# Expert up weights in one transfer per block, and a fourth expert with two groups

**Profile.** The page is one execution under the profiler, slowest core; times in us unless marked ns, Lnnn a source line. Parts: engine busy times, 40 slices in busy tenths (PEclk is TensorE's granted clock), DMA queues, the critical chain, the costliest instruction groups (busy, mean ns, idle before and its releaser), DMA issues.

```text
span 1293.6 us, 29466 instructions
## 1 busy us (share of the span) xinstructions
PE 1251.1 (97%) x13303; PEld 732.9 (57%) x13303; DVE 382.4 (30%) x484; ACT 246.3 (19%) x328; POOL 23.0 (2%) x38
## 2 busy tenths in 40 slices
PE   9999999999999999999999999999799999999775
PEld 6998888888999833453433643453243453355222
DVE  4777644444667520111120111002012002011102
ACT  5654543333573300000000000000000000000001
POOL 3000000000100000000000000000000000000000
PEclk9999999999999999999999999999999999999998
DMA  9842745523746899999999999999999999999994
GB/s 312 297 158 98 265 176 174 182 97 116 277 168 235 348 413 404 407 365 414 411 411 412 414 409 413 413 411 411 415 411 412 411 408 406 412 414 397 409 411 202
DMA packets 115972, 430.74 MB, mean 333 GB/s; under 512 B 10615, under 2 KB 17047, under 8 KB 101378
## 3 DMA queue, kind: packets, MB, share of 16 engines
q1 hardware_dynamic: 114226, 423.48, 83.5%
q0 software_dynamic: 1616, 5.33, 1.2%
HBM read 427.72 MB, written 2.11 MB: 332 GB/s over the span
## 4 chain that ended last, share of the span: by engine, by line
PE 87%; DMA 11%; DVE 1%; ACT 1%; issue 0%; SPq 0%; POOL 0%; POOLq 0%; DVEq 0%
PE psum L1907 34%; PE psum L1927 17%; PE psum L1428 9%; PE psum L1430 9%; PE psum L1429 9%; DMA ring<-in_moe_w 9%; PE psum L1644 1%; DMA ring<-in_moe_w_end 1%; PE psum L1881 1%; PE psum L1964 1%; PE psum L1856 1%; PE psum L1447 1%; PE psum L1780 0%; PE psum L1603 0%; PE psum L1604 0%; DMA x<-in_x 0%
## 5 line engine op out<-in xcount | busy, mean ns | idle before, releaser
L1907 PE MATMUL psum<-ring,xe 128*32 128x512 f32 (+1 forms) x5376 | 518.8, 541 | 18.5 <-DMA ring<-in_moe_w 13.5
L1907 PEld LDWEIGHTS psum<-ring,xe 128*32 128x32 f32 x5376 | 168.9, 110 | 348.1 <-issue 271.0
L1927 PE MATMUL psum<-ring,gT 128*32 128x256 f32 x4640 | 259.0, 379 | 9.0 <-DMA ring<-in_moe_w 9.0
L1927 PEld LDWEIGHTS psum<-ring,gT 128*32 128x32 f32 x4640 | 148.1, 110 | 123.3 <-issue 17.2
L1287 DVE TENSOR_TENSOR gate<-gate,psum 128x768 f32<-128x768 f32 (+3 forms) x32 | 24.5, 767 | 511.0 <-ACT gate L831 511.0
L926 DVE TENSOR_TENSOR wlo<-raw,whi 128x2048 fp32r<-128x2048 f32 (+1 forms) x66 | 145.3, 2228 | 58.7 <-ACT whi L657 58.7
L831 ACT ACTIVATE gate<-psum 128x768 f32<-128x768 f32 (+3 forms) x32 | 21.2, 661 | 611.0 <-PE psum L1907 611.0
L657 ACT CAST whi<-raw 128x2048 fp32r<-128x2048 f32 (+1 forms) x66 | 120.2, 1861 | 56.8 <-PE psum L1430 32.5
L1428 PE MATMUL psum<-whi,f_hi 128*128 128x512 f32 (+1 forms) x320 | 123.8, 387 | 1.0 <-DVE wlo L926 0.9
L1430 PE MATMUL psum<-whi,f_lo 128*128 128x512 f32 (+1 forms) x320 | 121.4, 379 | 0.0
L1429 PE MATMUL psum<-wlo,f_hi 128*128 128x512 f32 (+1 forms) x320 | 121.3, 379 | 0.0
(11 more groups left out here) (249 smaller groups left out, 774.1 us busy)
## 6 DMA issues: line engine op xcount, KB each, us to landing
ring<-in_moe_w SPq DMA_DIRECT2D x384, 512.0 KB, 14.9
ring<-in_moe_w SPq DMA_DIRECT2D x112, 1024.0 KB, 18.3
raw<-in_ffn_w SPq DMA_DIRECT2D x33, 1024.0 KB, 5.7
ring<-in_moe_w_end SPq DMA_DIRECT2D x64, 512.0 KB, 16.8
raw<-in_w_mix_in SPq DMA_DIRECT2D x21, 1024.0 KB, 7.4
raw<-in_w_mix_out SPq DMA_DIRECT2D x8, 1024.0 KB, 5.5
raw<-in_w_mix_in SPq DMA_DIRECT2D x4, 544.0 KB, 6.1
x<-in_x SPq DMA_DIRECT2D x2, 512.0 KB, 4.2
```

Of the source, the lines that this page charges most:

```text
L1907: ins = mm(banks(j, n)[o:o + 32, g, 0:2 * q].rearrange("p (i b c) -> p i b c", i=2, c=128), rows_[:, k * CAP + 32 * g:k * CAP + 32 * (g + 1)],
L1927: ins = mm(bank[bk][32 * q:32 * (q + 1), at_:at_ + 256], gT[j % 2][:, a:a + 32], w[:, o:o + 256], start=j == 0 and n == 0 and at_ == 0, st ...
```

**Timings so far.**

| | before |
|---|---|
| time, median of 3 | 1298.56 us (1297.44 to 1298.94) |
| profiled execution: its time, its span | 1295.39 us, 1293.6 us |
| mean granted TensorE clock | 0.996 |
| busy: PE, DVE, ACT | 1251.1 us (97%), 382.4 us (30%), 246.3 us (19%) |
| matmuls of e_up (L1907), of e_down (L1927) | 5376 in 518.8 us, 4640 in 259.0 us |
| DMA: moved, mean over the span | 430.74 MB, 333 GB/s |
| DMA in slices 21 to 39 of 40 | 397 to 415 GB/s, busy 90% or more |
| packets | 115972, of them under 8 KB 101378 |
| expert weights, issues | 384 of 512 KB (14.9 us to landing), 64 of 512 KB (16.8 us), 112 of 1024 KB (18.3 us) |
| TensorE waits for expert weights from 470 us on, in total | 28.4 us |

**Computes.**

```python
D_MODEL, SEQ, N_EXPERTS, TOP_K, FFN_EXPERT = 1024, 256, 8, 2, 3584

def swiglu(h, w1, w3, w2):
    return (jax.nn.silu(h @ w1) * (h @ w3)) @ w2

def moe_swiglu(h, w_router, w1, w3, w2):
    logits = jnp.einsum('bsd,de->bse', h, w_router).astype(jnp.float32)
    top_val, top_idx = lax.top_k(logits, TOP_K)
    top_w = jax.nn.softmax(top_val, axis=-1)
    gates = jnp.sum(jax.nn.one_hot(top_idx, N_EXPERTS, dtype=jnp.float32) * top_w[..., None], axis=-2)
    out = jnp.zeros_like(h)
    for e in range(N_EXPERTS):
        out = out + gates[..., e:e + 1].astype(h.dtype) * swiglu(h, w1[e], w3[e], w2[e])
    return out

def reference(...):
    for layer in range(DEPTH):
        ...                                       # mixers, x = x + mixed @ w_mix_out[layer]
        h = rmsnorm(x, g_ffn[layer])
        f = swiglu(...) if layer % 2 == 0 else moe_swiglu(h, moe_router[i], moe_w1[i], moe_w3[i], moe_w2[i])
        x = x + f
    return rmsnorm(x, g_final)
```

**Patch.** Host side, w1 and w3 of an expert are laid side by side in one array moe_up: per pair of blocks and partition two stretches of 8 KB, one for each block, each with its w1 part and its w3 part. A block is then one transfer of 128 rows of 8 KB at a 16 KB pitch instead of two of 128 rows of 4 KB. The semaphore counts 16 per block. LIGHT_PLACES gets a fourth member, and the table that puts the ranked experts (rank 0 is the most loaded of experts 1 to 7) at their places is rewritten for it. The first sweep is enough if the four least loaded of experts 1 to 7 have at most 64 tokens each (before: the three least loaded) and the others at most 96.

```diff
--- before.py
+++ after.py
@@ -45,7 +45,7 @@
 GROUPS = 3
 CAP = 32 * GROUPS
 LIGHT = GROUPS - 1
-LIGHT_PLACES = (1, 4, EXPERTS - 1)
+LIGHT_PLACES = (1, 3, 5, EXPERTS - 1)
 SWEEPS = -(-(SEQ - 32 * LIGHT) // CAP) + 1
 QUARTER = [256, 256, 256, 128]
 STEPS = len(QUARTER)
@@ -143,7 +143,7 @@
 
 
 def trunk(nc, x_in, w_mix_in, w_mix_out, g_mix, rel_bias, gla_w_gate, gla_b_gate, gla_g_norm, conv_w,
-          g_ffn, ffn_w1, ffn_w3, ffn_w2, moe_router, moe_w1, moe_w3, moe_w2, g_final, moe_w1_end, moe_w3_end,
+          g_ffn, ffn_w1, ffn_w3, ffn_w2, moe_router, moe_w2, g_final, moe_up,
           g_cols_in, consts_in, masks_in, onehot_in, out):
     raw_slot, raw_use, raw_before = raw_plan()
     ctx = ExitStack()
@@ -389,15 +389,9 @@
         def ring_slot(f):
             return f % RING
 
-        def is_down(f):
-
-            e, p = divmod(f % PER_SWEEP - 8, PER_EXPERT)
-            end = (36, 37) if e < EXPERTS - 1 else (32, 33)
-            return e >= 0 and (p in range(8, 12) or p in range(20, 24) or p in range(28, 32) or p in end)
-
-        def landings(f):
-
-            return sum(16 if is_down(g) else 32 for g in range(f % RING, f + 1, RING))
+        def fills(f):
+
+            return f // RING + 1
 
         def places_at(p):
 
@@ -491,14 +485,10 @@
                 nk = 1 if j < STEPS - 1 else 2
                 for b in some or range(KD // nk):
                     to, until = free_slot(f + b, turn)
-                    for i, (w, end) in enumerate(((moe_w1, moe_w1_end), (moe_w3, moe_w3_end))):
-                        if j < STEPS - 1:
-                            src = w[0].rearrange("e (k p) c -> p e k c", p=P)
-                            src = src[:, ds(who, 1), b, 1024 * j:1024 * (j + 1)]
-                        else:
-                            src = end.rearrange("e b p c -> p e b c")[:, ds(who, 1), b, :]
-                        sp.dma_start(to[:, 1024 * i:1024 * (i + 1)], src.rearrange("p e c -> p (e c)")
-                                     ).wait_op(moe_used, until, "sem-ge").then_inc(moe_full[ring_slot(f + b)], 16)
+                    pair, half = (8 * j + b) // 2, b % 2
+                    src = moe_up[:, pair].rearrange("e p two c -> p e two c")[:, ds(who, 1), half, :]
+                    sp.dma_start(to[:, :], src.rearrange("p e c -> p (e c)")
+                                 ).wait_op(moe_used, until, "sem-ge").then_inc(moe_full[ring_slot(f + b)], 16)
 
             def load_down(f, who, turn, j):
 
@@ -1270,7 +1260,7 @@
                 link(nc.vector.tensor_tensor(pairs, pairs, number.broadcast_to([P, n, n]), ALU.mult))
                 link(nc.vector.memset(load, 0.0))
                 link(nc.vector.tensor_reduce(load[:, 1:EXPERTS], pairs, AX, ALU.add))
-                for to, of, some in ((0, 0, 1), (1, 5, 1), (2, 1, 2), (4, 6, 1), (5, 3, 2), (7, 7, 1)):
+                for to, of, some in ((0, 0, 1), (1, 4, 1), (2, 1, 1), (3, 5, 1), (4, 2, 1), (5, 6, 1), (6, 3, 1), (7, 7, 1)):
                     nc.vector.tensor_copy(order[:, to:to + some], load[:, of:of + some])
                 link(nc.vector.memset(rank[:, 0:1], 0.0))
                 link(nc.vector.tensor_scalar(limit, rank, float(n - len(LIGHT_PLACES)), -32.0 * (GROUPS - LIGHT), ALU.is_ge, ALU.mult))
@@ -1890,7 +1880,7 @@
 
             def arrived(f, turn):
 
-                pe.wait_ge(moe_full[ring_slot(f)], landings(f))
+                pe.wait_ge(moe_full[ring_slot(f)], 16 * fills(f))
 
             def e_up(j, f, turn, rows_, some, n=GROUPS):
 
@@ -2103,10 +2093,13 @@
 
     taps = np.asarray(conv_w).reshape(DEPTH, 3, 2, P).transpose(3, 0, 2, 1).reshape(P, DEPTH * 6)
     given.update(conv_w=taps, gla_g_norm=np.asarray(gla_g_norm).T)
-    for name in ("moe_w1", "moe_w3"):
-        end = np.asarray(given[name])[0, :, :, 4 * sum(QUARTER[:-1]):]
-        given[name + "_end"] = end.reshape(EXPERTS, KD // 2, 2, P, -1).transpose(0, 1, 3, 2, 4).reshape(
-            EXPERTS, KD // 2, P, -1)
+    cut = 4 * sum(QUARTER[:-1])
+    w13 = np.stack([np.asarray(given.pop("moe_w1"))[0], np.asarray(given.pop("moe_w3"))[0]])
+    whole = w13[..., :cut].reshape(2, EXPERTS, KD // 2, 2, P, STEPS - 1, cut // (STEPS - 1))
+    whole = whole.transpose(1, 5, 2, 4, 3, 0, 6).reshape(EXPERTS, -1, P, 2, BLOCK)
+    end = w13[..., cut:].reshape(2, EXPERTS, KD // 4, 2, 2, P, F_EXPERT - cut)
+    end = end.transpose(1, 2, 5, 3, 0, 4, 6).reshape(EXPERTS, -1, P, 2, BLOCK)
+    given.update(moe_up=np.concatenate([whole, end], axis=1))
     given.update(g_cols=np.asarray(g_ffn)[1].reshape(KD, P).T)
     c, m, o = shape_constants()
     given.update(shape_consts=c, shape_masks=m, shape_buckets=o)
```

**Predicted.** The prediction took the weight stream to bound the expert stage: 1298.6 - 7 (stream rate) + 0.5 (ring full early), with 0 for the fourth light expert, gave about 1292 us, range 1282 to 1299.

**Outcome.** Faster: a run takes 1.0% less time than it did.

| | before | after |
|---|---|---|
| time, median of 4 | 1298.0 us (1297.29 to 1298.94) | 1284.63 us (1282.14 to 1286.43) |
| ratio | | 0.9895, 95% interval 0.9877 to 0.9914 |
| span of the profiled execution | 1293.6 us | 1280.2 us |
| PE busy | 1251.1 us | 1222.3 us |
| DMA moved | 430.74 MB | 430.63 MB |

The change took 13.4 us off, twice the 6.5 us of the forecast. The page of the kernel after: span, busy time, DMA share and GB/s in 40 slices, packets, the two groups of expert matmuls, and the issues of the weights.

What follows compares the result with a forecast made beforehand.

Steps and rivals of the forecast that it cites:

- half the credit for the rate: Expert stage's weight stream: up blocks at 416 instead of 404 GB/s save 15 us; half credited, 7 us off.
- the two rates: Last expert's windows: up blocks read at 404 GB/s, down blocks at 416; called weak, as inferred from order of issue.
- The fourth light expert: Expert stage: about 35 us less matmul work on TensorE, all becoming waits for weights; counted as 0 us.
- The ring that is full early in the stage: Early expert stage: a full ring of weights takes 0 to 1 us off the gain, entered as +0.5.
- the 220 MB of up weights in the 15 us: Up blocks behind the filled ring, some 220 MB: 544 us at 404 GB/s, 529 at 416.
- The further sweeps: Run if the fourth lightest expert exceeds 64 tokens: about 3,010 us in all; strongest way to slower, slower's chance 0.11.

**Why the time fell twice as far as forecast.**

- **The main cause is the length of the contiguous pieces in which the up weights are read.** From 600 us on the stream of weights never stops and everything waits for it in the end; its rate rose from 411 to 420 GB/s. Behind 600 us some 278 MB flow: 676 us at 411 GB/s, 662 us at 420, so 14.5 us less, against 13.4 measured. The stream's tail, in which only part of the DMA engines has work left, takes about 1 us of it back (6.8 us of idle share after, 5.7 before, by the windows at the end of this document). The new layout alone, with the old places of the light experts, took 1284.43 us, ratio 0.990 (0.988 to 0.992), and so all of it.
- **What makes a rate.** Taking 419.7 GB/s for 8 KB pieces and 407 for 4 KB ones (worked out from the mean of 411.3 of the kernels with 4 KB pieces, a third of whose bytes stand in 8 KB rows), one of 16 engines needs 312 ns and 161 ns for a piece: 151 ns per 4 KB and some 10 ns that every piece costs. Pieces of 2 KB should then give a mean of 395 to 397 GB/s; with the up weights cut so, 396 were measured and 1322.9 us. The packet records of the traces show the same without a fit: from 600 to 1240 us the median packet of 2, 4 and 8 KB takes 87, 161 and 313 ns, and one of 4 bytes 9 ns. Where inside an engine the 10 ns go, the trace does not show. The Trainium skill, "DMA: Bandwidth & Descriptors", section "Why small descriptors are slow (HBM only)", tells of a fixed overhead per packet of about 3 cycles. At the 850 MHz of that page's section "Specifications" this would be 3.5 ns, an estimate; the form agrees, the size does not, and the measured 10 ns are the figure to use. By its section "Where 436 GB/s comes from" the ports stop at 435 GB/s; 4096 bytes in 151 ns on each of 16 engines are 434 GB/s, an estimate from the fit, so the trace agrees. The same section has HBM bind a load at about 358 GB/s; with one core at work 411 and 420 GB/s were measured here, and the measurement decides.
- **What it was not.** One transfer in place of two: with one transfer of 256 pieces of 4 KB the ratio was 1.0003 (0.9994 to 1.0013) at 411 GB/s. The pitch: with two transfers of 4 KB rows at the 16 KB pitch of the kernel after it was 1.0000 (0.9990 to 1.0009), also at 411 GB/s.
- **The step that failed: half the credit for the rate.** The prediction read from windows of the last expert that up blocks flow at 404 GB/s and down blocks, which already had 8 KB rows, at 416, worked out 15 us from it, and then took only half, since both kinds overlap in the queues. Overlap takes nothing away. In the kernel before, where both kinds are mixed, an 8 KB packet takes 313 ns, as in the kernel after, where nearly all are of 8 KB, and a 4 KB packet takes 161 ns: each pays its own time whatever stands beside it, and the saving holds for every up block. The term was put at 7 us and measured 13.4; taken whole, it would have been 1.6 us too large.
- **That the two rates were read nearly right was luck in part.** 407 and 420 GB/s are the rates of the two kinds, 3% apart as read. But by the packets' sizes the windows read as up blocks held 74 and 76% of their bytes in 4 KB packets, and those read as down blocks 50 and 40%. Such mixtures should differ by some 4 GB/s (an estimate from 407 and 420), while the windows of 6 and 8 us beside them scatter between 402 and 423. Over the 36 windows of 5 us between 600 and 1240 us that held over 95% of their bytes in 4 KB packets, the mean is 407 GB/s.
- **The fourth light expert was rightly counted as nothing.** Alone it gave 1296.82 us, ratio 0.9996 (0.9986 to 1.0006). Its work was put at 35 us, by taking the 79 us of the light expert at place 1 from the 114 us of the heavy one at place 2. The third group of tokens is worth some 36 us where TensorE runs without waiting (20.60 less 13.73 us in each of three steps of up matmuls, 3.45 us in the fourth, 12.1 us in the down ones). That 35 came so close is luck: the difference holds 3.6 us of a gather that belongs to place 2 alone, and lacks 5.2 us, as three quarters of an expert's first step run before its place begins. TensorE's busy time fell by only 29 us (1251.1 to 1222.3), because a block that is waited for is counted longer: in the kernel after its 16 up matmuls take 1.92 us, and 1.72 us where they run on, and some 30 more blocks are waited for. The account closes: 28.8 us less busy are 13.4 us of time and 15.2 us more of waits for weights (28.4 to 43.6).
- **The ring that is full early in the stage costs more than the 0 to 1 us it was put at.** Both kernels moved as much from 440 to 600 us (401 and 402 GB/s, with 365 and 369 in the slice where the ring is full). There TensorE sets the pace, and a faster stream gains only behind it. Of the 220 MB of up weights in the 15 us, two thirds of the 278 MB, 185 MB, flow behind 600 us. The other 35 MB at 404 or at 416 GB/s differ by 2.5 us that could not be had. This is worked out, not tried; it leaves 13.2 of the 15.7 us that the 220 MB give before rounding.
- **The further sweeps did not run.** The kernel after moved 430.63 MB, and the kernel before 430.74 MB. The fourth lightest of experts 1 to 7 fits in 64 rows for these inputs; by the code, other inputs bring the further sweeps more easily than before the change, in exchange for a saving that the end does not see.

**To carry to other kernels.**

Where a stream of weights bounds the time, look early at the length of its contiguous pieces: 2, 4 and 8 KB pieces gave 385, 407 and 420 GB/s here (the first two worked out from streams with a third of their bytes in 8 KB pieces), and the DMA share, 1.04, 1.02 and 1.01, does not show the difference. If one part of a stream already has the shape that a change gives to the rest, the time of its packets, or its rate in windows that hold nothing else, is the forecast, to be taken in full over the bytes that move behind the last point where another engine sets the pace. Work taken off an engine that waits for the stream comes back as waiting, so a light expert that needs a condition on the data is not worth having while the stream is the bound.

**What the runs showed of the hardware.**

Longer pieces are also longer in the queues: a transfer of 1 MiB took a median 26.9 us from issue to landing in pieces of 8 KB, 20.1 us in pieces of 4 KB and 14.6 us in pieces of 2 KB, although the stream became slower each time. Issues of the up weights, with 4 KB and with 2 KB pieces:

```profile
ring<-in_moe_up SPq DMA_DIRECT2D x224, 1024.0 KB, 20.1
```

```profile
ring<-in_moe_up SPq DMA_DIRECT2D x224, 1024.0 KB, 14.6
```

The rate times this delay gives what is under way, an estimate: 11.3 MB, 8.3 MB and 5.8 MB, which are some 1,380, 1,680 and 2,110 pieces, down blocks counted in. The bytes halve and the pieces grow by half, so a limit on pieces fits better than one on bytes, but neither fits well; it stays open.

The stream does not end at once. In the kernel after, the rate falls from 414 GB/s at 1250 us to 270 and then to 205 to 242, at a DMA share of 0.50 to 0.59, until 1264 us:

```profile
1250.00:1252.00 2.00, 1.43 (x32) 0.61 (x24) 0.00 (x0) 0.00 (x0) 0.00 (x0) 1.00 0.99 414
1252.00:1254.00 2.00, 2.00 (x33) 1.03 (x33) 0.00 (x0) 0.09 (x1) 0.00 (x0) 1.00 0.64 270
1254.00:1256.00 2.00, 1.70 (x31) 1.13 (x32) 1.64 (x5) 0.30 (x1) 0.00 (x0) 1.00 0.58 242
1256.00:1258.00 2.00, 1.56 (x32) 0.74 (x28) 0.27 (x1) 0.00 (x0) 0.00 (x0) 1.00 0.59 242
1258.00:1260.00 2.00, 1.46 (x32) 0.64 (x28) 0.00 (x0) 0.00 (x0) 0.00 (x0) 1.00 0.50 205
1260.00:1262.00 2.00, 1.46 (x28) 0.65 (x24) 0.00 (x0) 0.00 (x0) 0.00 (x0) 1.00 0.50 209
1262.00:1264.00 2.00, 1.71 (x32) 0.78 (x24) 0.00 (x0) 0.00 (x0) 0.00 (x0) 1.00 0.51 213
1264.00:1266.00 2.00, 1.68 (x32) 1.13 (x32) 0.00 (x0) 0.00 (x0) 0.00 (x0) 1.00 0.31 127
```

In the kernel before, it was much the same from 1270 us on:

```profile
1268.00:1270.00 2.00, 1.93 (x32) 1.09 (x32) 1.65 (x5) 0.00 (x0) 0.00 (x0) 1.00 0.91 381
1270.00:1272.00 2.00, 1.72 (x32) 0.94 (x32) 0.00 (x0) 0.00 (x0) 0.00 (x0) 1.00 0.60 246
1272.00:1274.00 2.00, 1.48 (x28) 0.81 (x28) 0.00 (x0) 0.00 (x0) 0.00 (x0) 1.00 0.49 201
1274.00:1276.00 2.00, 1.47 (x32) 0.68 (x24) 0.00 (x0) 0.00 (x0) 0.00 (x0) 1.00 0.52 217
1276.00:1278.00 2.00, 1.38 (x29) 0.61 (x22) 0.00 (x0) 0.00 (x0) 0.00 (x0) 1.00 0.49 205
1278.00:1280.00 2.00, 1.69 (x32) 0.91 (x24) 0.00 (x0) 0.00 (x0) 0.00 (x0) 1.00 0.15 57
```

In the tail the 8 KB packets still take 309 ns each, so a share of 0.50 says that about half of the engines had run out of work while the others worked on at full pace, for some 10 us before and 14 us after. Which ones, and why they lag, was not looked at. Spread over all of them, that rest would end some 6 to 7 us earlier, by the idle share summed over these windows; this is an estimate and was not tried.
